# Splitting the matmuls of decay-tree levels 0 to 5 into 32-column quarters

### What does this kernel compute?

```
b = jnp.cumsum(logf, axis=1)
diff = b[:, :, None] - b[:, None, :]
decay = jnp.where(causal, jnp.exp(jnp.where(causal, diff, 0.0)), 0.0)
A = jnp.einsum('btk,btsk->bts', q, decay * k)          # per head
o = A @ v + (q * exp(b)) @ S0
```

### Which lines change?

For levels 0 to 5 and the four prompt chunks, each 128-column matmul becomes four. Each takes 32 source frames as its weights and the 32 target frames (level 0) or 16 (levels 1 to 5) of the same quarter as the moving data, and writes 32 partitions of the bank. The selects of levels 1 to 5 are as before. At level 0, where VectorE multiplied a whole chunk by the identity and thereby wrote zeros too, GpSimd clears `AT` once `ycl` is done, and VectorE writes four diagonal 32 x 32 blocks per chunk for all heads.

```
+                    elif v == 0:
+                        for s0 in range(0, P, 32):
+                            last = pe.matmul(g[s0:s0 + 32, 32 * h:32 * h + 32], K[:, h, t0 + s0:t0 + s0 + 32],
+                                             Q[:, h, q0 + s0:q0 + s0 + 32], start=True, stop=True)
                     else:
-                        last = pe.matmul(out, K[:, h, t0:t0 + P], q, start=True, stop=True)
+                        for s0 in range(0, P, 32):
+                            n0 = 64 * h + s0 // 2
+                            part = g[s0:s0 + 32, n0:n0 + 16].rearrange("p (b m) -> p b m", m=LEVELS[v - 1])
+                            last = pe.matmul(part, K[:, h, t0 + s0:t0 + s0 + 32], later_halves(Q[:, h, q0 + s0:q0 + s0 + 32], v),
+                                             start=True, stop=True)
...
-                if v == 0:
+                if v == 0 and c < 4:
+                    g3 = gbank(name)[:, 0:HH * 32].rearrange("p (h t) -> p h t", h=HH)
+                    if c == 0:
+                        dve.wait_ge(*at("at_zero", l, 1))
+                    for b in range(0, P, 32):
+                        mask = ident[b:b + 32, b:b + 32].unsqueeze(1).broadcast_to([32, HH, 32])
+                        ins = tt(dst[b:b + 32, :, b:b + 32], g3[b:b + 32], mask, ALU.mult)
+                    ins.then_inc(*group_free(name))
+                elif v == 0:
...
+            pool.wait_ge(*at("yc_lo", l, 1))
+            pool.memset(AT[:, :, :, :].rearrange("p c h t -> p (c h t)"), 0.0).then_inc(*inc("at_zero"))
             pool.wait_ge(*group_freed("st3", l))
```

More of the change, by code:

```diff
@@ L406, in program @@
         "cv_stats": 5, "cv_var": 5, "cv_std": 1, "cv_rstd": 1, "cv_norm": 5, "cv_gain": 5, "cv_done": 5,
-        "cm_wsTs0": 1, "cm_wsTs": 1, "cm_mixed": 5, "yc_hi": 1, "yc_lo": 1,
+        "cm_wsTs0": 1, "cm_wsTs": 1, "cm_mixed": 5, "yc_hi": 1, "yc_lo": 1, "at_zero": 1,
         "f_sig": 8, "f_done": 12,
```

### What does the profiler show before the change?

How to read it: one execution, slowest core, us unless ns; L and a number is a source line. 1 busy time by engine, 2 the same in 40 slices (tenths; PEclk the granted TensorE clock), 3 DMA queues, 4 the chain that set the end, 5 groups by cost and what they waited for, 6 DMA issues and landing times.

```text
span 2020.7 us, 38211 instructions
## 1 busy us (share of the span) xinstructions
PE 1997.1 (99%) x15468; PEld 1920.0 (95%) x15468; DVE 1357.7 (67%) x2223; ACT 880.1 (44%) x1578; POOL 81.7 (4%) x96
## 2 busy tenths in 40 slices
PE   7999999999999999999999999999999999999999
PEld 6899999898999999999998999989889999999998
DVE  5587646775269998863468865477734889888433
ACT  4363134444344555553245521454443454556322
POOL 1000000000001000000110000010000100000100
PEclk9999999999999999999999999999999999999999
DMA  5232222322232233332332222132212323333321
GB/s 177 73 85 70 57 56 69 94 55 53 53 103 76 84 99 91 105 97 87 91 93 75 79 79 74 41 96 61 63 37 79 95 78 89 97 94 113 88 87 53
DMA packets 287918, 163.99 MB, mean 81 GB/s; under 512 B 8984, under 2 KB 279552, under 8 KB 287744
## 3 DMA queue, kind: packets, MB, share of 16 engines
q1 hardware_dynamic: 283712, 152.07, 26.6%
q0 software_dynamic: 3552, 8.36, 1.4%
q10 hardware_dynamic: 480, 1.13, 0.2%
HBM read 156.86 MB, written 4.66 MB: 80 GB/s over the span
## 4 chain that ended last, share of the span: by engine, by line
PE 95%; DVE 3%; issue 1%; ACT 1%; DMA 0%; ACTq 0%; DVEq 0%
PE acc L873 45%; PE ring L1283 12%; PE acc L859 7%; PE acc L1253 6%; PE ring L897 4%; PE acc L1283 3%; PE ring L981 2%; PE ring L1136 2%; PE ring L1155 1%; PE acc L897 1%; PE ring L1144 1%; PE ring L1206 1%; PE ring L1188 1%; DVE wlo L2378 1%; PE ring L1495 1%
## 5 line engine op out<-in xcount | busy, mean ns | idle before, releaser
L2378 DVE TENSOR_TENSOR wlo<-raw,whi 128x1024 fp32r<-128x1024 f32 (+2 forms) x372 | 326.0, 883 | 291.2 <-ACT whi L1621 289.9
L1621 ACT ACTIVATE whi<-raw 128x512 fp32r<-128x512 f32 (+1 forms) x371 | 287.9, 784 | 471.8 <-PE acc L873 386.8
L873 PE MATMUL acc<-xh,whi 128*128 128x272 f32 x992 | 229.8, 313 | 4.3 <-DVE xl L2378 3.4
L873 PE MATMUL acc<-xh,wlo 128*128 128x272 f32 x992 | 206.1, 289 | 0.0
L873 PE MATMUL acc<-xl,whi 128*128 128x272 f32 x992 | 206.0, 289 | 0.0
L873 PEld LDWEIGHTS acc<-xh,whi 128*128 128x128 f32 x992 | 157.4, 190 | 20.5 <-issue 10.8
L873 PEld LDWEIGHTS acc<-xl,whi 128*128 128x128 f32 x992 | 157.1, 190 | 0.0
L873 PEld LDWEIGHTS acc<-xh,wlo 128*128 128x128 f32 x992 | 156.6, 190 | 0.0
L1283 PE MATMUL ring<-xb,whi 128*128 128x272 f32 x768 | 147.0, 289 | 2.1 <-ACT xf L1621 2.0
L873 PE MATMUL acc<-hh,whi 128*128 128x272 f32 x704 | 146.0, 289 | 0.0
L873 PE MATMUL acc<-hl,whi 128*128 128x272 f32 x704 | 145.2, 287 | 0.0
(11 more groups left out here) (505 smaller groups left out, 4707.5 us busy)
## 6 DMA issues: line engine op xcount, KB each, us to landing
raw<-in_w_in_dram SPq DMA_DIRECT2D x104, 512.0 KB, 3.7
raw<-in_w_up_dram SPq DMA_DIRECT2D x88, 512.0 KB, 3.8
raw<-in_w_down_dram SPq DMA_DIRECT2D x32, 512.0 KB, 4.0
raw<-in_w_o_dram SPq DMA_DIRECT2D x16, 512.0 KB, 4.0
raw<-in_w_down_dram SPq DMA_DIRECT2D x16, 384.0 KB, 3.3
raw<-in_w_pc_dram SPq DMA_DIRECT2D x16, 256.0 KB, 2.8
raw<-in_w_pb_dram SPq DMA_DIRECT2D x16, 256.0 KB, 2.7
raw<-in_w_pa_dram SPq DMA_DIRECT2D x16, 256.0 KB, 2.7
```

Source lines behind the costliest of these rows:

```text
L873: last = pe.matmul(dst[:, b * 512:b * 512 + HALF], w[:, c:c + P], x[:, k0 + a, b * HALF:(b + 1) * HALF], start=start and a == 0 and q == 0 ...
L1621: return act.activation(dst, src, ACT.Copy)
L2378: return dve.tensor_tensor(out, a, b, op)
```

### How fast was the old version?

| what | value |
|---|---|
| device time, median of three executions | 2021.78 us (2021.36 to 2022.97) |
| span of the profiled execution | 2020.7 us |
| TensorE busy (matmul / weight load) | 99% / 95% of the span |
| VectorE busy | 67% |
| ScalarE busy | 44% |
| GpSimd busy | 4% |
| chain that ended last, share of TensorE | 95% |
| of it, line 981 | 2% |

### Did it help?

New time over old: 0.9897, so faster.

The change made the kernel faster: 2002.97 us (median of four executions, 1999.64 to 2006.00) against 2022.38 us (2021.36 to 2026.46) in the same comparison, a ratio of 0.9897 with a 95% interval of 0.9879 to 0.9916. That is 20.8 us less by the ratio; the forecast was 2009 us, about 13 us less.

What follows compares the result with a forecast made beforehand. The prediction took TensorE to bound the kernel where the change acts; 2 layers x (2 x 1.1 + 3 x 1.25) = 12 us less, up to 19 us with full overlap, gave 2009 us, 8 in 10 between 2002 and 2015.

Steps and rivals of the forecast that it cites:

- TensorE bounds the stage, and what a level loses comes off the end: In the eight tree levels TensorE goes from one product to the next; two layers sum to 12 us less.
- A quarter's pass costs 18 ns, as at level 6, so a level saves 1.25 us: Levels 1 to 5: 128 passes at level 6's pace take 2.3 us; levels 3 to 5 give the full 1.25 us.
- the case of full overlap: Levels 1 to 5: four groups overlapping, 10 ns a pass, 2.2 us less a level, up to 19 us in all.
- VectorE caps levels 1 and 2 at 1.1 us: Weight split after five selects: 0.9 us slack plus first select 0.3 us earlier, so about 1.1 us each.
- Level 0 gains nothing: Sixteen selects near 0.30 us, about 4.8 us, then sample and split end at 187.2, no earlier than the product begins now.
- GpSimd's clear is not in the way: Level 0's clear: 6.5 us at the additions' pace, holding level 0 for 2 us; a plain fill under half that.
- The way to a slower end: Tree levels: neighbouring groups don't overlap, 128 passes at 45 ns take 5.8 us a level, near 2044 us; slower 0.06.
- Later stages keep the gain: Stages behind the tree: they are TensorE's too, so the saving of 12 us, up to 19 us, stays.

### Why was the prediction wrong?

The main cause of the measured gain is the price of a pass in levels 1 to 5. With 128-column weights a recorded pass cost about 110 ns; in 32-column quarters sent to the four column groups in turn it costs 9.8 ns. There are four times as many passes, so a level's prompt part fell from 3.52 to 1.25 us. The runs split this in two. With the same quarters issued for one column group after the other, a pass cost 20.7 ns, a level took 2.65 us, and the two stages took 9.6 us less than in the kernel before; the turns between the groups give the other 12.6 us of the 22.2 us. Under both lies one pace: a column group, the 32 partitions that a quarter writes, starts a pass every 32 ns, and groups work side by side.

Point by point:

- *TensorE bounds the stage, and what a level loses comes off the end.* Right in the main: ten levels lost 22.2 us and the time fell by 20.8 us by the ratio.
- *A quarter's pass costs 18 ns, as at level 6, so a level saves 1.25 us.* This is the step that failed. It measured 9.8 ns and 2.3 us at levels 3 to 5. The 18 ns were the price of a pass while two column groups work, not the price of a pass: at level 6 each of two groups starts one every 32 ns, 16.0 ns between starts with both, and in the change four groups bring that to 9.0 ns. Counted by group, level 6 has 32 passes in each of its two and took 1.14 us; a level of the change has 32 in each of its four and took 1.25 us. Level 6 kept its 1.14 us when other frames were moved or other columns written. The prediction named 10 ns as the case of full overlap, which is what came, but gave it only the far end of its sum, 19 us, where its own terms make 17.6 us (2 x (2 x 1.1 + 3 x 2.2)).
- *VectorE caps levels 1 and 2 at 1.1 us.* Wrong. They gained 2.05 us each, so this term was also half of what it should be. The prediction moved the first select forward by 0.3 us and left the rest of the row of selects as it was, 0.89 us apart. That spacing was TensorE's, which delivered a chunk each 0.88 us. Delivered faster, four selects ran in 2.48 us, the weight split started 3.5 us after the level's first pass instead of 5.0 us, and TensorE did not wait for it there. What did cap these levels is a bank: the sample's group waits until the first select has freed one, which makes them 0.3 us worse than levels 3 to 5.
- *Level 0 gains nothing.* Right, and for the reason given: sixteen selects of 0.30 us take 4.85 us where four of 0.69 us stood, and TensorE waits 1.5 us for the weight split behind them. With level 0 alone put back whole, its step took 13.23 us against 13.24 us, and the time was the same (ratio to before 0.9892 against 0.9897).
- *GpSimd's clear is not in the way.* Right: 1.81 us, over before the first select needs it.
- *The way to a slower end: 45 ns a pass if neighbouring groups don't overlap.* It did not come, since groups do overlap: issued for one group after the other, a pass cost 20.7 ns, and that kernel was still 8.7 us faster than the one before. The 45 ns were too much as well: they share out among eight passes the 113 ns from the last of them to the next wide product, while the passes themselves start 32 ns apart. Without any overlap 128 of them would take, as an estimate from that step, 4.1 us a level, still more than the 3.52 us before, so the sign of this rival was right and its size was not.
- *Later stages keep the gain.* In part. The profiled execution lost 16.6 us, not 22.2: behind the tree, in work that is the same in both kernels, its granted clock stood at 0.57 over 318 to 326 us and over 1298 to 1310 us, where the kernel before had 0.66 over 5 us in the first layer and none in the second. Executions of one program differ in this, from 1999.64 us at a mean clock of 0.997 to 2006.00 us at 0.994; whether the change makes such stretches more frequent was not settled.

The Trainium skill, in TensorE: Matmul & The Clock Gate, section LDWEIGHTS (loading the stationary operand), says that a weight load's time follows its columns, columns / 1.2 ns; as an estimate, 107 ns at 128 columns and 27 ns at 32. The trace agrees at 128 (about 110 ns a pass, whether 128 or 64 columns were moved), and at 32 it does not contradict it: one column group starts a pass, load and multiplication together, every 32 ns. In TensorEngine Tiling (Array Packing), section Key Properties, the Trainium skill says that different tiles can load weights and multiply in parallel, and in section Theoretical Speedup it gives up to 4 times where the small dimension is 32 or less. The trace agrees: passes start 32 ns apart with one group at work, 16.0 ns with two and 9.0 ns with four, about 3.5 times as close as with one.

### What carries over to other kernels?

Where only blocks on a diagonal are kept, cut the weights to the block, and issue the blocks so that successive matmuls go to different column groups; the order alone was worth a factor of two here. Price a small pass by its column group: read one group's step from the trace, count the passes of each group, and ask how many groups work at a time. Eight passes divided into their time gave 35 to 45 ns and a level on two groups 18 ns, while both hold the same step of 32 ns a group; with four groups in turn that makes 8 ns, and 9.0 ns were measured from start to start. An interval between two instructions of a waiting engine is the pace of whoever feeds it until the trace shows otherwise.

### What did the runs show of the hardware?

A column group started one float32 pass with 32-column weights every 32 ns: the eight passes of the sample in one group, the 64 passes of level 6 in two (16.0 ns between starts) and, as far as the steps tell, the 128 of a level in four (9.0 ns). The trace does not name the group of a pass. With 32 columns moved instead of 16 the pace was hardly another: 20.1 against 20.7 ns with one group after the other. Nor did that order keep the groups apart: a second series of starts began 153 ns after the first pass of a group's eight, so a pass cost 20.7 ns and not 32 ns, and with two groups in turns it cost 11.8 ns. Level 6 took 1.14 us for its 64 passes, 18 ns each with the ends, in every kernel whose level 6 was read.
